# Hybrid Hyena, mLSTM and RG-LRU block: V2's convolution first, the last key convolution in parts, output weights and MLP pieces between other work, three heads' outputs ahead

**Profiler page.** How to read it: one execution, slowest core, us unless ns; L and a number is a source line. 1 busy time by engine, 2 the same in 40 slices (tenths; PEclk the granted TensorE clock), 3 DMA queues, 4 the chain that set the end, 5 groups by cost and what they waited for, 6 DMA issues and landing times.

```text
span 933.2 us, 14435 instructions; the slowest of 8 cores (919.2 to 933.2 us)
## 1 busy us (share of the span) xinstructions
PE 852.5 (91%) x6114; PEld 557.7 (60%) x6114; DVE 559.3 (60%) x722; ACT 451.8 (48%) x673; POOL 54.6 (6%) x71
## 2 busy tenths in 40 slices
PE   4578999999999799999999989999869789999996
PEld 1343344333665454666677745565758678888885
DVE  3383777745274763777888971627554575555644
ACT  4547786234540320289886223434555364445442
POOL 0001111110000000122320000000000000000000
PEclk9789999989999999999999999999888979999998
DMA  7977434554121002000020110010220826555621
GB/s 188 317 264 247 148 106 142 172 190 170 46 91 48 1 1 57 1 1 2 1 62 11 46 46 1 1 46 1 91 91 1 288 84 248 204 182 201 221 76 46
DMA packets 33988, 96.55 MB, mean 103 GB/s; under 512 B 3585, under 2 KB 20610, under 8 KB 27906
## 3 DMA queue, kind: packets, MB, share of 16 engines
q1 hardware_dynamic: 28676, 76.76, 24.9%
q0 software_dynamic: 5248, 18.88, 6.3%
HBM read 94.57 MB, written 1.05 MB: 102 GB/s over the span
## 4 chain that ended last, share of the span: by engine, by line
PE 66%; DVE 15%; ACT 10%; DMA 5%; issue 3%; SPq 1%; POOL 0%; POOLq 0%; DVEq 0%; ACTq 0%
PE pb L1706 22%; PE pb L2207 9%; PE pb L2219 9%; PE pb L1922 3%; PE pb L1704 2%; PE pb L2065 2%; DMA arena<-in_ada_w 2%; PE pb L1781 2%; DVE arena L1503 2%; DMA arena<-in_mlp_w 2%; PE pb L1793 2%; PE pb L1685 2%; PE pb L1936 2%; PE pb L1988 1%; PE pb L1808 1%
## 5 line engine op out<-in xcount | busy, mean ns | idle before, releaser
L1706 PE MATMUL pb<-arena 128*128 128x512 f16 (+2 forms) x1296 | 275.3, 362 | 5.8 <-DVE affA L1139 3.2
L1706 PEld LDWEIGHTS pb<-arena 128*128 128x128 f16 x1296 | 122.7, 99 | 155.6 <-issue 53.7
L615 ACT ACTIVATE arena<-pb 128x256 f32<-128x256 f32 (+2 forms) x112 | 56.7, 526 | 189.9 <-PE pb L1706 141.7
L1704 PE MATMUL pb<-arena 128*128 128x256 f16 (+1 forms) x960 | 114.7, 279 | 1.9 <-ACT arena L615 1.4
L1704 PEld LDWEIGHTS pb<-arena 128*128 128x128 f16 x960 | 94.7, 99 | 27.9 <-issue 10.0
L2207 PE MATMUL pb<-arena 128*128 128x256 f16 x768 | 88.5, 276 | 1.2 <-ACT arena L1010 1.2
L2219 PE MATMUL pb<-arena 128*128 128x256 f16 x768 | 86.3, 273 | 0.0
L2207 PEld LDWEIGHTS pb<-arena 128*128 128x128 f16 x768 | 76.0, 99 | 11.4 <-issue 1.4
L2219 PEld LDWEIGHTS pb<-arena 128*128 128x128 f16 x768 | 75.1, 98 | 9.0 <-DVE arena L1659 0.3
L1624 DVE SCALAR_TENSOR_TENSOR arena<-arena 128x2048 f16<-128x2048 f32 x16 | 36.7, 2292 | 33.7 <-ACT arena L993 33.7
L993 ACT ACTIVATE arena<-arena 128x2048 f16<-128x2048 f32 x16 | 30.6, 1910 | 38.7 <-PE pb L2219 34.3
(11 more groups left out here) (265 smaller groups left out, 1216.3 us busy)
## 6 DMA issues: line engine op xcount, KB each, us to landing
arena<-in_mlp_w SPq DMA_DIRECT2D x32, 1024.0 KB, 7.7
arena<-in_ada_rest POOLq DMA_DIRECT2D x32, 512.0 KB, 4.3
arena<-in_x_cols SPq DMA_DIRECT2D x8, 1024.0 KB, 11.3
arena<-in_ada_w SPq DMA_DIRECT2D x4, 2048.0 KB, 23.7
arena<-in_w_out SPq DMA_DIRECT2D x8, 512.0 KB, 5.5
arena<-in_Fm POOLq DMA_DIRECT2D x8, 256.0 KB, 7.0
arena<-in_w_q SPq DMA_DIRECT2D x2, 1024.0 KB, 7.0
arena<-in_w_k SPq DMA_DIRECT2D x2, 1024.0 KB, 6.6
```

The costliest lines, as they stand in the source:

```text
L615: ins = act.activation(d, s, func, scale=1 / WS)
L1704: mm = pe.matmul(pb[:, u % 2, 0:WIDTH[e]], hT[:, k, hs, c0:c0 + P], w[:, ws, k, 0:WIDTH[e]], **flags)
L1706: mm = pe.matmul(pb[:, u % 2, 0:n], w[:, ws, k, P * tile:P * tile + P], hT[:, k, hs, c0:c0 + n], **flags)
```

**Starting point.**

| profiled execution, slowest core | |
|---|---|
| time of the execution | 934.95 us |
| span in the profile | 933.2 us |
| spans of the 8 cores | 919.2 to 933.2 us |
| TensorE busy | 852.5 us (91%) |
| VectorE busy | 559.3 us (60%) |
| ScalarE busy | 451.8 us (48%) |
| chain that ended last | PE 66%, DVE 15%, ACT 10%, DMA 5%, issue 3% |
| mean granted TensorE clock, by core | 0.957 to 0.965 |

**Reference program.**

```python
hx, hc = modulate(x, norm1_g, mod, 0), modulate(ctx, norm1_g, mod_c, 0)
z = h @ w_in                                   # one projection for all groups
# Hyena, 256 channels: z = dwconv3(z); x0, x1, v = split(z)
y_hy = x0 * longconv(x1 * v, filt, bias)       # by DFT
# mLSTM, 4 heads x 128: q, k = silu(dwconv4(.)); chunks of 128, both directions
C_new = a * C + s * einsum('l,ld,le->de', w, v, k)
h_ml = (S @ v + wi * (C0 @ q)) / max(abs(den), exp(-m))
y_ml = head_rmsnorm(h_ml, g) * sigmoid(o_pre)
# RG-LRU, 256 channels: linear scans in both directions
y_rg = head_rmsnorm(h_rg * gelu(gate_pre), g)
x = x + mod[2] * (concat([y_hy, y_ml, y_rg]) @ w_out)
x = x + mod[5] * (square(relu(modulate(x, norm2_g, mod, 3) @ w1)) @ w2)
out = rmsnorm(x, final_g)
```

**Patch.** V2's convolution moves from the start of the second half of the long convolution to the end of the first half, and the weight splits of rgx and v01 move with it. The second half of the last key convolution is cut in three parts, put around the outputs of head 1 and the states of head 2. Own decays of head 2 go inside a projection unit. High parts of output weights are cast inside the weighted keys of heads 2 and 3, and low parts before and inside the states of head 3. The roots, head outputs and the turn of heads 0 and 1 go ahead of head 3's outputs; head 3's follow alone. The norm's gains get another place and are loaded earlier, the first two blocks of each MLP weight are loaded and split earlier, and x's own tokens are loaded after them.

```diff
         YO = rows[:, 0:2 * NH, D - P:D]
-        gmlb = rows[:, 2 * NH:3 * NH, D - P:D]
+        gmlb = view(WB + 32, [NH, P])
         yT = hT[:, :, :, 2 * D:2 * D + OWN]
...
-            for i, k in enumerate(WORD):
+            def load_wo(i):
                 if i >= 4:
                     sp.wait_ge(S("wo_hi"), i - 3)
-                sp.dma_start(wos[i], dr["w_out"][P * k:P * k + P, :].rearrange("p (a n) -> p a n", a=2)
+                sp.dma_start(wos[i], dr["w_out"][P * WORD[i]:P * WORD[i] + P, :].rearrange("p (a n) -> p a n", a=2)
                              ).then_inc(S(f"wo_in{i % 4}"), 16)
...
-            sp.dma_start(gmlb, dr["gml"].rearrange("a (h n) -> a h n", h=NH).broadcast_to([P, NH, DH])).then_inc(S("gml_in"), 16)
-            sp.dma_start(XO, dr["x_own"].rearrange("p (k t) -> p k t", k=KT)).then_inc(S("tail_in"), 16)
-            sp.wait_ge(S("p_mm"), len(UNITS))
...
-            for s in range(2):
-                load_w1(s)
-            sp.wait_ge(S("o_hm"), NH)
-            sp.wait_ge(S("o_sq"), 2 * NH)
-            for s in range(2):
-                load_w2(s)
+            for i in range(6):
+                load_wo(i)
+            sp.wait_ge(S("k_cv"), NH)
+            sp.dma_start(gmlb, dr["gml"].rearrange("a (h n) -> a h n", h=NH).broadcast_to([P, NH, DH])).then_inc(S("gml_in"), 16)
+            sp.wait_ge(S("w_lo"), len(GROUPS))
+            load_w1(0)
+            sp.wait_ge(S("p_mm"), LAST["o01"])
+            load_w1(1)
+            load_wo(6)
+            load_wo(7)
+            sp.wait_ge(S("st_mm"), 40)
+            load_w2(0)
+            sp.wait_ge(S("st_mm"), 20 * NH)
+            load_w2(1)
+            sp.wait_ge(S("wo_lo"), KT)
+            sp.dma_start(XO, dr["x_own"].rearrange("p (k t) -> p k t", k=KT)).then_inc(S("tail_in"), 16)
             for s in range(2, NSTEP):
                 sp.wait_ge(S("w1_lo"), s - 1)
                 load_w1(s)
...
-                            act.wait_ge(S("zp_free"), 3)
+                            act.wait_ge(S("zp_free"), 4)
                         if i and b == 0:
...
                 for i in range(NTC):
                     n = (L // P + i) % NTC
...
                                        scale=WC[:, n, 4 * d + h:4 * d + h + 1]).then_inc(S("kw"), 1)
+                    if i == 1:
+                        for w in beside:
...
             output_gates("o01", 0)
-            weighted_keys(2)
+            weighted_keys(2, beside=(0, 1))
             output_gates("o01", 1)
             head_squares(1)
             own_decays(2)
             key_silu(3)
-            wo_hi(0)
-            output_gates("o23", 0)
-            wo_hi(1)
             wo_hi(2)
             wo_hi(3)
-            weighted_keys(3)
+            output_gates("o23", 0)
+            weighted_keys(3, beside=(4, 5))
             output_gates("o23", 1)
             head_squares(2)
             own_decays(3)
-            for i in range(4, KT):
-                wo_hi(i)
-            act.activation(MR[:, 0:1], eps_c[:], ACT.Sqrt).then_inc(S("y_rs"), 1)
-            head_squares(3)
-            act.wait_ge(S("o_sq"), 2 * NH)
-            act.wait_ge(S("y_rs"), 1)
-            act.activation(MR, MS, ACT.Sqrt, scale=1.0 / DH, bias=eps_c[:]).then_inc(S("y_rs"), 1)
-            for q in range(2):
+            def roots(hs):
+                r, of = (a.rearrange("p (t h) -> p t h", t=2)[:, :, hs] for a in (MR, MS))
+                act.wait_ge(S("o_sq"), 2 * hs.stop)
+                act.activation(r, of, ACT.Sqrt, scale=1.0 / DH, bias=eps_c[:]).then_inc(S("y_rs"), 1)
+            def y_high(q):
                 act.wait_ge(S("y_tr"), q + 1)
                 act.activation(yT[:, 2 + 2 * q:4 + 2 * q, 0, :], pb[:, 2 + q, :].rearrange("p (k t) -> p k t", k=2), ACT.Copy
                                ).then_inc(S("y_hi"), 1)
...
+            roots(slice(0, 3))
+            wo_hi(6)
+            wo_hi(7)
+            act.wait_ge(S("st_mm"), 20 * NH)
+            w1_hi(0)
+            w1_hi(1)
+            y_high(0)
+            head_squares(3)
+            roots(slice(3, 4))
+            y_high(1)
+            w2_hi(0)
             def root_of_sum(n):
                 act.wait_ge(S("n2_mm"), 2 * n + 1)
                 act.activation(RSQ, pb[:, 0 if n else 6, 0:OWN // 4], ACT.Sqrt, scale=1.0 / D, bias=eps_c[:]
                                ).then_inc(S("n2_rs"), 1)
-            w1_hi(0)
-            w2_hi(0)
             for k in range(KT):
                 act.wait_ge(S("o_x1"), k + 1)
...
                     dve.wait_ge(S("hy_done"), 1)
-                    for i, (dst, ready) in enumerate(((U, LAST["x1t1"]), (V2, LAST["vt1"]))):
-                        dve.wait_ge(S("p_ev"), ready)
-                        conv(dst, 3, col("hyc", 3 * (3 + 2 * i), 3), ZP[i]).then_inc(S("zp_free"), 1)
+                    conv(U, 3, col("hyc", 3 * 3, 3), ZP[0]).then_inc(S("zp_free"), 1)
...
+                    split_lo(G["v01"])
                 dve.wait_ge(S("hy_x1"), 4 * j + 4)
                 turned_groups(j)
                 if j == 0:
                     split_lo(G["rgg"])
...
                 dve.wait_ge(S("hy_xt"), 4 * j + 4)
                 products(j, 0)
                 for i in range(1, 4):
                     products(j, i)
                     turned_own(j, i - 1)
+                if j == 0:
+                    split_lo(G["rgx"])
                 turned_own(j, 3)
                 if j == 0:
-                    split_lo(G["rgx"])
+                    dve.wait_ge(S("p_ev"), LAST["vt1"])
+                    conv(V2, 3, col("hyc", 3 * 5, 3), ZP[1]).then_inc(S("zp_free"), 1)
                 else:
                     dve.wait_ge(S("hy_pr"), 16)
...
+            def last_key_conv(part):
+                wc, zz, n = col("mlc", 4 * (NH + 3), 4), ZK[1], L // 2
+                dst = KX[1][:, n:2 * n]
+                if part == 0:
+                    dve.wait_ge(S("p_ev"), FIRST["k01"] + (NB + 1) * 4)
+                    ch(dve.memset(zz[:, 1 + L:L + 3], 0.0))
+                    ch(dve.tensor_scalar(dst, zz[:, n:2 * n], wc[:, 0:1], None, ALU.mult))
+                for k in ((1, 2), (3,), ())[part]:
+                    ch(dve.scalar_tensor_tensor(dst, zz[:, n + k:2 * n + k], wc[:, k:k + 1], dst, ALU.mult, ALU.add))
+                if part == 2:
+                    conv(KX[1][:, L:LT], 4, wc, ZKC[1], n=TC).then_inc(S("k_cv"), 1)
             def own_keys(h):
                 dve.wait_ge(S("k_ok"), h + 1)
                 dve.tensor_copy(KO[:, h, :], KX[h % 2][:, own(OWN)]).then_inc(S("o_ko"), 1)
...
+            def states(h, between=()):
                 dve.wait_ge(S("st_mm"), 20 * h + 4)
                 dve.tensor_copy(CST[:, 0, h, :], pb[:, 4, 0:DH + 1])
                 dve.tensor_copy(CST[:, 1, h, :], pb[:, 5, 0:DH + 1]).then_inc(S("st_add"), 1)
                 for g in range(NCORES):
+                    if g < len(between):
+                        wo_lo(between[g])
                     dve.wait_ge(S("st_mm"), 20 * h + 4 + 2 * (g + 1))
                     part = pb[:, 4 + g % 2, 0:DH + 1]
                     dve.wait_ge(S("st_add"), 9 * h + 1 + g)
...
             own_queries(1)
-            key_conv(3, 1)
+            last_key_conv(0)
             own_outputs(1)
+            last_key_conv(1)
             states(2)
+            split_lo(G["o23"])
+            last_key_conv(2)
             own_scores(2)
-            split_lo(G["o23"])
             own_queries(2)
-            own_keys(3)
-            own_outputs(2)
             dve.wait_ge(S("p_mm"), LAST["k23"])
             dve.wait_ge(S("cn_y"), 1)
             for at in (0, 6):
                 src = CV[:, at // 3:at // 3 + 2, :]
                 ch(dve.tensor_copy(yT[:, at:at + 2, 0, :], src))
                 dve.tensor_tensor(yT[:, at:at + 2, 1, :], src, yT[:, at:at + 2, 0, :], ALU.subtract).then_inc(S("c_lo"), 1)
-            for i in range(4):
-                wo_lo(i)
-            states(3)
-            own_scores(3)
-            wo_lo(4)
-            own_queries(3)
-            for i in range(5, KT):
-                wo_lo(i)
-            own_outputs(3)
+            own_keys(3)
+            own_outputs(2)
+            wo_lo(0)
+            wo_lo(1)
+            states(3, between=(2, 3))
             dve.wait_ge(S("gml_in"), 16)
             dve.wait_ge(S("p_ev"), LAST["o23"])
             for t in range(2):
                 ch(dve.tensor_tensor(OG[:, t, :].rearrange("p (h n) -> p h n", h=NH), OG[:, t, :].rearrange("p (h n) -> p h n", h=NH),
                                      gmlb, ALU.mult))
-            dve.wait_ge(S("y_rs"), 2)
-            ch(dve.reciprocal(MR, MR))
-            for q in range(2):
-                for h in (2 * q, 2 * q + 1):
-                    for t in range(2):
-                        ins = dve.scalar_tensor_tensor(YO[:, 4 * t + h, :], QZ[:, h, P * t:P * t + P], MR[:, 4 * t + h:4 * t + h + 1],
```

(70 more changed lines are left out.)

**Predicted.** TensorE was taken to bound the kernel, the gain being its waits for VectorE and the slower clock after them. 6.0 + 7.9 + 2.0 + 6.5 + 3.0 - 3.0 = 22.4 us off 934.9 gave 912.5 us, range 903 to 922.

**After the run.** The kernel now needs 3.4% less time.

The changed kernel takes 902.8 us (median of 4 runs, lowest 902.61) against 935.13 us before (median of 4). The ratio is 0.9661, with a 95% interval of 0.9644 to 0.9677: 32.3 us or 3.4% faster. The forecast was 912.5 us with a range from 903 to 922, so the time came out at the range's lower end. Runs in which the cores of a die showed a lower clock than the others are left out of the ratio and of what follows.

What follows compares the result with a forecast made beforehand.

Steps and rivals of the forecast that it cites:

- V2's convolution: Before the second long convolution: VectorE's gating wait of 5.0 us goes, plus about 1.0 us from the moved weight split.
- The waits around the last heads: Around the last two heads: cutting VectorE's row of pieces apart removes 2.7 + 1.7 + 3.5 = 7.9 us of waits.
- The casts and splits put into the state loops: In ScalarE's two state loops and between VectorE's sums: inserted copies and splits make TensorE wait, costing 3.0 us.
- The strongest rival named: Heads 2 and 3: inserted pieces stall each state loop 4.3 us, clock stays low, stretch loses some 9; about 938 us.
- The clock: Granted clock of 0.89 over 30 us and 0.75 over 25 us: shorter waits give back 6.5 of 9.6 us.
- Head outputs ahead: At L2165: computing head outputs ahead removes most of its 3.1 us wait, taken as 2.0 us.
- The tail: In the tail: ready MLP pieces let VectorE take residual sums as the output projection delivers them, winning 3.0 us.

**Why the forecast had the direction and mechanism but too small a gain.**

**The main cause.** Four waits of TensorE for VectorE, each of 2.6 us or more and 15.8 us together (5.0 before the second long convolution, 2.7, 2.6 and 5.5 around heads 2 and 3), shrank to 0.7, none, 0.9 and 1.2 us, and the granted clock in the heads' stretch, which had been 0.89 from 650 to 680 us and 0.75 from 680 to 705 us, stayed at 1.00. TensorE's list of matmuls is the same, and these places lie on it, so what they won arrived: of the 34.5 us that the slowest core won, 28.4 are in the two stages that hold them. Putting parts back one at a time shows it: the last key convolution in one piece cost 5.3 us of the whole time and the output weights' casts and splits in rows 4.5 us; head 2's decays ahead of their projection unit cost 4.4 to 4.8 us of the heads' stage. With V2's convolution moved alone the kernel before won 6.3 us. In the heads' stage the single undoings, with the head outputs' 1.7 us, add up to 4.8 + 4.5 + 6.2 + 1.7 = 17.2 us (each the mean of the cores), where the mean core won 18.7.

**Where the missing gain was.** The sum came to 22.4 us and the slowest core won 34.5. Up to head 1's decays 6.0 us were forecast and 7.3 came, in the heads' stage 13.4 and 21.1, behind it 3.0 and 6.1. In the heads' stage TensorE's idle time fell from 15.1 to 3.0 us, 12.1 less where 7.9 + 2.0 - 3.0 = 6.9 were forecast; the other 9.0 us are the same matmuls at a higher clock, where 6.5 were forecast.

**V2's convolution: right.** 6.0 us were forecast. Alone it won 6.3 us, and on the slowest core the stage from the first inverse transform to head 1's decays became 7.3 us shorter.

**The waits around the last heads: right in kind.** 7.9 us of wait were to go. The 2.7 us behind the last key convolution (L2046) went, the 2.6 us for head 2's scores (L2097) became 0.9, and the 5.5 us behind the four splits in a row (L2065) became 1.2: 2.7 + 1.7 + 4.3 = 8.7 us. Only for two of them was cutting up VectorE's work the cure. For head 2's scores VectorE itself had waited 4.6 us for ScalarE; there TensorE got 16 projection matmuls to do meanwhile, and with these put back behind, the wait was 2.6 us again.

**The casts and splits put into the state loops: the step that failed.** The forecast took 3.0 us off for them. Head 2's loop took 7.54 us with two casts inside and 7.53 us without; head 3's, with two casts and two splits inside, took 8.4 us, 0.8 more than head 2's. In head 2's loop TensorE waits 0.7 us for VectorE's copies with or without the casts, and ScalarE, at 0.38 us a chunk, waits 0.4 and 0.7 us for TensorE behind them: it has room for the casts. The strongest rival named, some 938 us by stalled loops, lay on this ground and was far off. It was also sized wrongly: it gave each loop 4.3 us, but the two splits stand in head 3's loop alone, and its loss of 9 us in the heads' stretch doesn't add up from the terms given.

**The clock: mis-sized.** Two thirds of the 9.6 us lost between 650 and 705 us were to come back. Nearly all came back: the granted clock reads 1.00 in every window from 640 to 714 us, and in the heads' stage the matmuls took 9.0 us less. The stretch from 730 to 745 us, at 0.89, was left out of the sum; there four turns and the last 96 matmuls of the output projection took 1.12 and 11.56 us, and took 0.60 and 10.64 us after, 1.4 us less.

**Head outputs ahead: more gain than forecast, for another reason.** 2.0 of 3.1 us were to go by the order of the heads; all 3.1 us went. But with the old order put back alone only 1.1 us of wait returned and the stage grew by 1.7 us. In the kernel before VectorE was kept for 2.3 us on the slowest core by the load of the norm's gains, which then stood behind all output weights. On the eight cores this load kept VectorE for 0.5 to 3.1 us, and TensorE's longest wait before the turns was 0.9 to 3.5 us, on each core 0.3 to 0.4 us more than VectorE's. Core 1, where the load came nearly in time (VectorE, then TensorE):

```profile
714.63 1.42 DVE L1602 TENSOR_TENSOR arena<-arena 128x512 f32<-128x512 f32 x2 [0.50 <-DMA arena<-in_gml]
...
717.52 0.66 PE L2165 MATMUL pb<-ident,arena 128*128 128x128 f32 x4 [0.87 <-DVE arena L1609]
```

So most of this wait was the late load. The earlier load was not tried alone.

**The tail: right in kind, mis-sized.** 3.0 us were forecast and 6.1 came on the slowest core, 4.0 on the mean core; 0.9 of the 6.1 are the output projection's last 96 matmuls above. With the MLP weights loaded, cast and split late again TensorE waited 5.7 us before the sum of squares and two runs took 909.3 and 910.1 us.

**What the sum didn't see: the other cores.** Before, the three stages together took 619.6 to 628.4 us on the eight cores, after 593.8 to 594.1. The waits of 2.7, 2.6 and 5.5 us in the heads' stage were the same on each core, but the slow clock behind them wasn't, and neither was the wait that followed the gains' load. TensorE idled 12.8 to 15.5 us in that stage, and the rest of it took 60.5 to 64.1 us; after, it idled 3.0 us and the rest took 54.2 us on every core. Here is the stretch behind the same wait in the kernel before, on core 1 and then on core 6:

```profile
658.25 1.09 PE L2046 MATMUL pb<-ident,arena 128*128 128x128 f32 x4 [2.67 <-DVE arena L1546]
659.13 1.93 PE L2065 MATMUL pb<-arena 128*128 128x129 f32 x8
661.73 0.68 PE L2065 MATMUL pb<-arena 128*128 128x129 f32 x4 [0.67 <-DVE arena L1515]
```

```profile
664.95 0.98 PE L2046 MATMUL pb<-ident,arena 128*128 128x128 f32 x4 [2.68 <-DVE arena L1546]
665.72 1.93 PE L2065 MATMUL pb<-arena 128*128 128x129 f32 x8
668.32 1.20 PE L2065 MATMUL pb<-arena 128*128 128x129 f32 x4 [0.67 <-DVE arena L1515]
```

Four matmuls take 0.68 us on core 1, already at full clock, and 1.20 us on core 6. The time is that of the slowest core, so the waits cost what they cost the unluckiest core: 34.5 us were won there, 29.5 us on the mean core. The Trainium skill, "TensorE: Matmul & The Clock Gate", section "What's actually happening", says that the gate's watching runs freely, so that the moment of a clock change differs from run to run. By that rule cores with the same waits differ, and the trace agrees: 4 matmuls behind the same 2.7 us wait took 0.68 or 1.20 us.

**What to carry to other kernels.**

Where one engine's list bounds the kernel, price a wait at its length plus the slow clock behind it: here a wait of 2.7 us that one undoing brought back cost the stage 4.0 to 5.6 us, by core. Cut another engine's long row into pieces and lay them where the bounding engine has a wait of its own anyway; such pieces can be free, as two casts of 1.0 us were in a loop of 7.5 us. Look for what is left: a wait of 2.6 us for ScalarE at 535 us stands in the changed kernel too, with the granted clock at 0.66 in the 5 us behind it. Before shortening a chain, look at what ended the idle time of the engine that feeds it: a 256 KB load far back in the queue held VectorE for 2.3 us.

**What the runs showed of the hardware.**

Waits of 0.7 to 1.2 us between heads left the granted clock at 1.00, that is 2.4 GHz; behind each wait of 2.6 to 3.0 us there matmuls ran at half of it, the level of 1.2 GHz, for a few us: 24 matmuls took 4.56 us instead of 2.78. One such wait cost 1.4 to 3.1 us of slow matmuls beyond its length. Short waits are no safe ground everywhere: in the tail, behind waits of 1.1 and 1.2 us with 8 matmuls of 64 columns between them, the granted clock was 0.67 over 5 us. The Trainium skill, "TensorE: Matmul & The Clock Gate", section "Why this matters for your kernels", tells to keep idle gaps between bursts of matmuls short lest the clock falls; the trace agrees, and here gaps of 2.6 us were already enough.

The heads' stage took 57.1 to 57.2 us on all cores once those waits were gone, and 73.3 to 79.5 us with them. Of that spread 2.7 us is idle time, which goes with when the gains' load landed, and 3.6 us the speed of the same matmuls.
